# A macaron decoder block on 8 cores: feed-forward stages over pairs of token tiles, in two parts of D_FF, with a ring of 6 weight slots

**Profiler page.** How to read it: one execution, slowest core, us unless ns; L and a number is a source line. 1 busy time by engine, 2 the same in 40 slices (tenths; PEclk the granted TensorE clock), 3 DMA queues, 4 the chain that set the end, 5 groups by cost and what they waited for, 6 DMA issues and landing times.

```text
span 2389.1 us, 35614 instructions; the slowest of 8 cores (2374.6 to 2389.1 us)
## 1 busy us (share of the span) xinstructions
PE 2329.3 (97%) x11900; PEld 1098.8 (46%) x11900; DVE 801.0 (34%) x1283; ACT 778.5 (33%) x1503; POOL 342.5 (14%) x481
## 2 busy tenths in 40 slices
PE   6899999999999999999999999999999999999998
PEld 2344444444444444445444444444444444444443
DVE  2134232533324323244232533225232252342322
ACT  2126222362222533126222352223512244235221
POOL 2133111321112201122000300003000030030000
PEclk9999999999999999999999999999999999999999
DMA  9979999899899986999789755779445484444462
GB/s 184 183 113 181 187 173 172 177 218 200 161 189 197 238 199 141 216 213 286 181 173 242 217 197 163 212 194 256 148 144 196 154 244 146 133 169 141 125 236 80
DMA packets 160878, 440.74 MB, mean 184 GB/s; under 512 B 52160, under 2 KB 56384, under 8 KB 160704
## 3 DMA queue, kind: packets, MB, share of 16 engines
q0 software_dynamic: 41136, 147.38, 37.8%
q1 hardware_dynamic: 80256, 278.96, 35.5%
q10 hardware_dynamic: 39312, 12.14, 3.4%
HBM read 517.61 MB, written 58.72 MB: 241 GB/s over the span
## 4 chain that ended last, share of the span: by engine, by line
PE 87%; DMA 7%; POOL 2%; issue 1%; DVE 1%; ACT 1%; ACTq 0%; SPq 0%; POOLq 0%; DVEq 0%
PE ps L335 49%; PE ps L346 24%; PE ps L358 7%; PE ps L565 4%; DMA ring<-wf 3%; DMA ring<-scr 2%; PE ps L317 1%; DMA y<-h 1%; DMA h<-x 1%; DMA qkT<-x 1%; POOL qs L1282 1%; POOL qsin L1279 0%; POOL qsin L1280 0%; POOL qrot L1285 0%; PE ps L470 0%
## 5 line engine op out<-in xcount | busy, mean ns | idle before, releaser
L335 PE MATMUL ps<-xnT,ring 128*128 128x512 bf16 x5632 | 1243.8, 380 | 6.3 <-DMA ring<-scr 5.3
L335 PEld LDWEIGHTS ps<-xnT,ring 128*128 128x128 bf16 x5632 | 547.9, 98 | 650.5 <-issue 12.6
L346 PE MATMUL ps<-ring,actT 128*128 128x512 bf16 x2816 | 622.9, 382 | 13.6 <-DMA ring<-wf 13.3
L1012 DVE TENSOR_TENSOR actT<-silu,ps 128x512 bf16<-128x512 f32 x352 | 241.9, 687 | 1006.0 <-PE ps L335 887.7
L346 PEld LDWEIGHTS ps<-ring,actT 128*128 128x128 bf16 x2816 | 276.0, 98 | 348.2 <-issue 26.5
L744 ACT ACTIVATE silu<-ps 128x512 f32<-128x512 f32 x352 | 210.5, 598 | 682.3 <-PE ps L335 673.4
L1263 POOL DMA_DIRECT2D ring<-wf x280 | 149.6, 540 | 1288.7 <-PE ps L335 748.9
L358 PE MATMUL ps<-ring,xmT 128*128 128x512 bf16 x1280 | 289.2, 380 | 0.4 <-issue 0.4
L1020 DVE SCALAR_TENSOR_TENSOR h<-ps,h 128x512 f32<-128x512 f32 x128 | 88.3, 691 | 385.9 <-PE ps L346 385.5
L358 PEld LDWEIGHTS ps<-ring,xmT 128*128 128x128 bf16 x1280 | 123.0, 98 | 137.6 <-issue 2.2
L686 ACT ACTIVATE xnb<-h 128x1024 bf16<-128x1024 f32 x72 | 76.1, 1057 | 332.2 <-DVE h L1020 140.0
(11 more groups left out here) (75 smaller groups left out, 1142.0 us busy)
## 6 DMA issues: line engine op xcount, KB each, us to landing
ring<-scr SPq DMA_DIRECT2D x360, 512.0 KB, 4.9
ring<-wf POOLq DMA_DIRECT2D x280, 512.0 KB, 18.2
scr<-ring SPq DMA_DIRECT2D x80, 512.0 KB, 9.6
h<-x SPq DMA_DIRECT2D x32, 512.0 KB, 18.2
y<-h SPq DMA_DIRECT2D x32, 512.0 KB, 12.8
qkT<-x SPq DMA_DIRECT2D x24, 512.0 KB, 11.8
gain<-gains ACTq DMA_DIRECT2D x4, 512.0 KB, 10.5
rope<-c_rope SPq DMA_DIRECT2D x8, 256.0 KB, 5.1
```

Of the source, the lines that this page charges most:

```text
L335: r = e.matmul(out=psum[2 * (f % 2) + half][:], lhsT=w[:, half, kc, :], rhs=xnT[:, kc, :], start=(kc == 0), stop=(kc == KC - 1))
L346: r = e.matmul(out=psum[4 + tt][:], lhsT=actT[:, f, tt * 128:(tt + 1) * 128], rhs=w[:, m % 4, :], start=(f == 0), stop=(f == NF - 1))
L1012: e.tensor_tensor(out=actT[:, f, :], in0=silu_t[f % 2][:], in1=psum[2 * (f % 2) + 1][:], op=ALU.mult).then_inc(s_act, 1)
```

**Timings so far.**

| what | value |
|---|---|
| time, median of 3 runs | 2389.26 us (2387.78 to 2414.15) |
| the profiled execution | span 2389.1 us (its slowest core; the cores' spans 2374.6 to 2389.1) |
| TensorE matmul (PE) busy | 2329.3 us, 97% of the span |
| VectorE, ScalarE, GpSimd busy | 801.0, 778.5, 342.5 us |
| first gate matmul starts at | 26.23 us |
| DMA moved | 440.74 MB; the casting queue took 37.8% of 16 engines' span for 280 blocks, the SyncE queue 35.5% |
| mean granted TensorE clock, dies 0 and 1 | 0.994, 0.995 |
| x, y rows (512 KB each), us from issue to landing | 18.2, 12.8 |

**Reference program.**

```python
def swiglu(x, w1, w3, w2):
    return (silu(x @ w1) * (x @ w3)) @ w2          # w1, w3: 1024x2816, w2: 2816x1024

h = x
h = h + 0.5 * swiglu(rmsnorm(h, ffn1_norm), ffn1_w1, ffn1_w3, ffn1_w2)
proj = rmsnorm(h, mix_norm) @ w_in                 # w_in: 1024x2560
u_pool, q, k, v, g = split(proj, [512, 1024, 1536, 2048])
a = pool_mixer(u_pool, pool_w, pool_scale)         # trailing means over 2, 4, 8, 16 tokens, per-group map
b = retention(q, k, v, g, ret_norm)                # 4 heads, rope, chunks of 128, per-head norm, silu(g) gate
h = h + concat([a, b]) @ w_out                     # w_out: 1024x1024
h = h + 0.5 * swiglu(rmsnorm(h, ffn2_norm), ffn2_w1, ffn2_w3, ffn2_w2)
return rmsnorm(h, final_norm)
```

**Patch.**

- The feed-forward stages work on pairs of tiles: `xnT` and `actT` hold 1024 tokens, and a weight block, once in its slot, serves both tiles. The stream has 376 blocks where it had 640.
- D_FF is split in two parts of 12 and 10 blocks of 128. Each part runs its gates and then its down products, and its result is added to `h`, so `h` gets two additions per stage where it had one.
- The first part of the covering stage stands beside the mixer of the pair's first tile, the second beside that of the second tile.
- The ring has 6 slots instead of 11. All blocks but those of the projections are stored to the copy at their first use; the projection blocks at their second or third.
- Only norms 0 and 1 are transposed by TensorE; the other 22 by DMA transposes on ScalarE's queue.
- Eight rows of x are loaded ahead of the first stage where there were four. Several small tiles share memory; the rope table has one buffer and the load of its next part stands at the output map.

```diff
--- before.py
+++ after.py
...
 NTT = 4
+NR = 8
 KC = 8
 NF = 22
-NG = 11
+FH = (12, 10)
+F0 = (0, 12)
 H = 4
 C = 128
 EPS = 1e-6
 NSTREAM = 80
-NS = 11
-LAG = 4
+NS = 6
+LAG = 3
+SCRATCH = 4096
...
-        hbuf = [sb(f"h{i}", [128, NTT, D], F32) for i in range(2)]
+        hbuf = [sb(f"h{i}", [128, NR, D], F32) for i in range(2)]
         xnb = sb("xnb", [128, NTT, D], BF)
-        xnT = sb("xnT", [128, KC, T], BF)
+        xnT = sb("xnT", [128, KC, 2 * T], BF)
         xmT = sb("xmT", [128, KC, T], BF)
         mixT = xmT
         pooled = xmT[:, 0:4, :]
-        actT = sb("actT", [128, NF, T], BF)
+        actT = sb("actT", [128, FH[0], 2 * T], BF)
         ring = [sb(f"ring{i}", [128, 2048], BF) for i in range(NS)]
...
+        def cover(i):
+            p, half = divmod(i, 2)
+            return (p + 1, 0, half) if p < last else (last - 1, 1, half)
+
+        def unit(p, ff, f, sub):
+            return ffn_no(p, ff) * 2 * NF + 4 * (f // 2) + 2 * sub + f % 2
+
+        def units_of(half):
+            return [(f, sub) for j in range(F0[half], F0[half] + FH[half], 2) for sub in range(2) for f in (j, j + 1)]
+
+        def down_no(p, ff, half, dh, row):
+            return ffn_no(p, ff) * 32 + half * 16 + dh * 8 + row + 1
...
+        for half in range(2):
+            enqueue_gates(0, 0, half)
+            enqueue_down(0, 0, half)
+        for p in range(NP):
+            for half in range(2):
+                enqueue("in", 2 * p + half, 0, 10)
+                enqueue_gates(*cover(2 * p + half))
+                enqueue("wo", 2 * p + half, 0, 4)
+                enqueue_down(*cover(2 * p + half))
+            if p < last - 1 or p == last:
+                for half in range(2):
+                    enqueue_gates(p, 1, half)
+                    enqueue_down(p, 1, half)
...
-        stored_at = {k: min(1 + k % 4, NT - 1) for k in range(NSTREAM)}
+        stored_at = {k: 1 + k % 2 if 33 <= k < 43 else 0 for k in range(NSTREAM)}
...
         def slot_read(n):
-            st, ti, k = stream[n]
+            st, i, k = stream[n]
             if st in ("a1", "a2"):
-                return s_pa, a_idx(ti, st == "a2") * 2 * NF + 2 * k + 2
+                return s_pa, 2 * unit(i, st == "a2", k, 1) + 2
             if st in ("b1", "b2"):
-                return s_pb, a_idx(ti, st == "b2") * 8 + 4 * ((4 * k + 3) // NF) + 4
+                half, m = (0, 4 * k + 3) if k < 6 else (1, 4 * (k - 6) + 3)
+                return s_pb, down_no(i, st == "b2", half, m // FH[half], NR - 1)
             if st == "in":
-                return s_proj, ti * 20 + (7, 8, 12, 16, 20)[k // 2]
-            return s_wo, ti * 8 + 4 * (k // 2) + 4
+                return s_proj, i * 20 + (7, 8, 12, 16, 20)[k // 2]
+            return s_wo, i * 8 + 4 * (k // 2) + 4
...
-            def gate_up(ti, ff, f):
-                a = a_idx(ti, ff)
-                if f == 0:
-                    n = n2_idx(ti) if ff else n1_idx(ti)
+            def gate_up(p, ff, f, sub):
+                u = unit(p, ff, f, sub)
+                if f in F0:
+                    n = norm_no["n2" if ff else "n1", 2 * p + sub]
                     for tt in range(NTT):
                         wait_xT(e, n, tt)
-                w = need("a2" if ff else "a1", ti, f)[:].rearrange("p (a k f) -> p a k f", a=2, k=KC)
+                w = need("a2" if ff else "a1", p, f)[:].rearrange("p (a k f) -> p a k f", a=2, k=KC)
                 for half in range(2):
-                    if f >= 1 and a * NF + f >= 2:
+                    if u >= 2:
                         if half == 0:
-                            e.wait_ge(s_silu, a * NF + f - 1)
+                            e.wait_ge(s_silu, u - 1)
                         else:
-                            e.wait_ge(s_act, a * NF + f - 1)
+                            e.wait_ge(s_act, u - 1)
                     for kc in range(KC):
-                        r = e.matmul(out=psum[2 * (f % 2) + half][:], lhsT=w[:, half, kc, :],
-                                     rhs=xnT[:, kc, :], start=(kc == 0), stop=(kc == KC - 1))
+                        r = e.matmul(out=psum[2 * (u % 2) + half][:], lhsT=w[:, half, kc, :],
+                                     rhs=xnT[:, kc, sub * T:(sub + 1) * T], start=(kc == 0), stop=(kc == KC - 1))
                     r.then_inc(s_pa, 1)
 
-            def down(ti, ff, dh, tt):
-                a = a_idx(ti, ff)
-                for f in range(NF):
-                    m = dh * NF + f
-                    w = need("b2" if ff else "b1", ti, m // 4)[:].rearrange("p (a d) -> p a d", a=4)
-                    if tt == 0 and dh == 0:
-                        e.wait_ge(s_act, a * NF + f + 1)
-                    r = e.matmul(out=psum[4 + tt][:], lhsT=actT[:, f, tt * 128:(tt + 1) * 128],
-                                 rhs=w[:, m % 4, :], start=(f == 0), stop=(f == NF - 1))
-                r.then_inc(s_pb, 1)
+            def down_half(p, ff, half):
+                nf = FH[half]
+                for dh in range(2):
+                    for row in range(NR):
+                        if h_down(p, ff, half, dh, row) > 4:
+                            e.wait_ge(s_h, h_down(p, ff, half, dh, row) - 4)
+                        for f in range(nf):
+                            m = dh * nf + f
+                            w = need("b2" if ff else "b1", p, 6 * half + m // 4)[:].rearrange("p (a d) -> p a d", a=4)
+                            if dh == 0 and row in (0, NTT):
+                                e.wait_ge(s_act, unit(p, ff, F0[half] + f, row // NTT) + 1)
+                            r = e.matmul(out=psum[4 + row % 4][:], lhsT=actT[:, f, row * 128:(row + 1) * 128],
+                                         rhs=w[:, m % 4, :], start=(f == 0), stop=(f == nf - 1))
+                        r.then_inc(s_pb, 1)
 
...
+            for f, sub in units_of(0):
+                if (f, sub) == (0, 1):
                     for tt in range(NTT):
-                        wout(i, dh, tt)
-                a_end = (a_idx(i + 1, 0) + 1) * NF
-                for tt in range(NTT):
-                    e.wait_ge(s_h, h_done("wo", i, 1, tt))
-                    down(i + 1, 0, 0, tt)
-                    if not by_dma(n2_idx(i)):
-                        if tt == 0:
-                            e.wait_ge(s_silu, a_end)
-                        if tt == 1:
-                            e.wait_ge(s_act, a_end)
-                        tr(n2_idx(i), tt, 0)
-                for tt in range(NTT):
-                    e.wait_ge(s_h, h_done("b1", i + 1, 0, tt))
-                    down(i + 1, 0, 1, tt)
-                if i == last - 1:
-                    break
-                for f in range(NF):
-                    gate_up(i, 1, f)
-                    if 2 <= f < 6:
-                        if f < 4:
-                            e.wait_ge(s_h, h_done("b1", i + 1, 1, f - 2))
-                        tr(nm_idx(i + 1), f - 2, 4)
-                for dh in range(2):
-                    for tt in range(NTT):
-                        if dh == 0:
-                            if tt == 0:
-                                wait_xT(e, nm_idx(i + 1), 2)
-                            if tt == 1:
-                                wait_xT(e, nm_idx(i + 1), 3)
-                            if tt >= 2:
-                                e.wait_ge(s_h, h_done("b1", i + 1, 1, tt))
-                        else:
-                            e.wait_ge(s_h, h_done("b2", i, 0, tt))
-                        down(i, 1, dh, tt)
-                        if by_dma(n1_idx(i + 2)):
-                            continue
-                        if dh == 0 and tt == 1:
-                            e.wait_ge(s_silu, (a_idx(i, 1) + 1) * NF)
-                            tr(n1_idx(i + 2), 0, 0)
-                        if dh == 0 and tt == 2:
-                            e.wait_ge(s_act, (a_idx(i, 1) + 1) * NF)
-                            tr(n1_idx(i + 2), 1, 0)
-                        if dh == 1 and tt < 2:
-                            tr(n1_idx(i + 2), 2 + tt, 0)
-            for f in range(SPLIT):
-                gate_up(last - 1, 1, f)
-                if f >= 2:
-                    e.wait_ge(s_h, h_done("b1", last, 1, f - 2))
-                    tr(nm_idx(last), f - 2, 4)
-            tr(nm_idx(last), 2, 4)
-            tr(nm_idx(last), 3, 4)
-            projections(last, False)
-            for f in range(SPLIT, NF):
-                if f == SPLIT + 1:
-                    e.wait_ge(s_qkT, last * 4 + 4)
-                    e.wait_ge(s_st, 2 * (last * 4 + 3) + 1)
-                gate_up(last - 1, 1, f)
-                retention_piece(last, f - SPLIT)
-            for dh in range(2):
-                for tt in range(NTT):
-                    wout(last, dh, tt)
-            a_end = (a_idx(last - 1, 1) + 1) * NF
-            for tt in range(NTT):
-                e.wait_ge(s_h, h_done("wo", last, 1, tt))
-                down(last - 1, 1, 0, tt)
```

(238 more changed lines are left out.)

703 lines of the change are left out of this document (275 added, 428 removed).

**Effect.** Slower: a run takes 2.0% more time than it did.

The changed kernel takes 2446.7 us (median; its lowest execution 2440.64 us) against 2392.56 us for the kernel before in the same measurement: a ratio of 1.0205, with a 95% interval from 1.0148 to 1.0262. The ratio compares only executions in the faster of two states, in which the changed kernel took 2440.64, 2440.8 and 2446.7 us; the median counts two slow ones too. The kernel is slower by about 50 us; the interval reaches to both sides of 2%. The profiled execution spans 2439.3 us on its slowest core, against 2389.1 us before.

The account below looks back on a forecast made before the run. TensorE, busy for 97% of the span, was taken to bound the kernel. From 2389 us, 61 us were to go and 39 us to come, giving 2367 us, between 2335 and 2402; within 2% had 0.75.

Parts of the forecast that it names:

- The clock: Around a wait for weight blocks the clock dips to 0.97; without such waits it may give back 5 us.
- The transposes taken from PE: On TensorE, 416 of the 480 small transposes go, at 0.079 us each: 33 us saved.
- The waits taken away: TensorE's waits for weight blocks, 13.3 and 5.3 us, and those ahead of transposes outside the start, some 5 us, go.
- The ring of 6: First two projections wait for their fourth block: 2.3 us in five tiles, 5 us in three with casts, 26 us added.
- The way that the prediction gave for a slower kernel: Projection casts near 18 us, two 10 us stalls per such stage, lower clock: 2420 us; slower by over 2% had 0.08.
- The start, the norms ahead of projections, and the tail: Added: 5 us for the second tile's rows, 5 us for DMA transposes ahead of projections, 3 us for tail stores.

Follow-up runs that it names:

- both edits: Changed kernel with four norms ahead of the four transposes and nine ring slots, first norm's gain in all norms: ratio 0.9912 to the kernel before.

**Why the prediction was wrong.**

The forecast was 2367 us, a little faster, from 61 us removed and 39 us added; the kernel became slower by about 50 us, outside the range. The step that failed: the prediction took the additions and norms to stay hidden behind the down products, and had no term for them, nor for what it costs ScalarE to issue the transposes that TensorE gave up.

**The main cause is the order of ScalarE's instructions in the norms beside the down products, now that a down result takes about half the time.** With D_FF in parts of 12 and 10 blocks, PE makes a down result every 10 x 0.216 = 2.16 us in the second part, where a result of all 22 blocks took 4.75 us. A row of norm beside it is a loop through two engines: square and root on ScalarE (1.06 + 0.19 + 0.29 us), reciprocal and product on VectorE (0.16 + 1.28 us), issue of the DMA transpose on ScalarE (1.25 us), and then the next row; with the gaps it took 4.80 us in the trace. VectorE, which makes the additions between these rows, moved at that pace too, so the four PSUM banks filled and PE waited 37.3 us for `h`, and the gates behind waited 16.0 us for a silu that stood behind the last transposes. With nothing changed but that order (four squares and roots first, then four transposes) these waits fell to 5.9 and 2.8 us, and the ratio to the kernel before went from 1.0205 to 0.9984. The number of additions, doubled from 128 to 256, isn't the cause: it was the same in that run, and addition and norm of a row then came 2.16 us apart.

The kernel before had no such loss, for two reasons. First, its program had no such loop. Beside the down products stood the mixer's norms, whose transposes TensorE made, and the norms whose transposes ScalarE issued had them one row behind or after two rows; to issue a row's transpose directly ahead of the next row's square came with the change. Second, its results were 4.75 us apart. In a stretch with DMA transposes one issue held ScalarE for 4.88 us, two additions were late, and PE still ran the down products in one piece:

```profile
1192.61 38.15 PE L346 MATMUL ps<-ring,actT 128*128 128x512 bf16 x176
...
1196.04 4.88 ACTq L731 DMA_TRANSPOSE xnT<-xnb  x1
...
1204.49 1.28 DVE L1020 SCALAR_TENSOR_TENSOR h<-ps,h 128x512 f32<-128x512 f32 x2
```

How much each of the two is worth was not measured: no run issues the transposes row by row beside undivided down products. Where no transposes are issued, VectorE's additions (L1020) and ScalarE's squares (L686) go at PE's pace:

```profile
1221.37 0.69 DVE L1020 SCALAR_TENSOR_TENSOR h<-ps,h 128x512 f32<-128x512 f32 x1 [4.06 <-PE ps L346]
...
1222.26 1.06 ACT L686 ACTIVATE xnb<-h 128x1024 bf16<-128x1024 f32 x1 [3.21 <-DVE rstd L969]
...
1226.12 0.69 DVE L1020 SCALAR_TENSOR_TENSOR h<-ps,h 128x512 f32<-128x512 f32 x1 [2.59 <-PE ps L346]
```

These rows could have told it before the run: 4.75 us from one addition to the next, in which VectorE waited 2.6 to 4.1 us for PE and ScalarE stood idle for 3.2 us until the addition was made. To halve that interval needed the sum of the norm's row beside it, with the issue of its transpose, and the sum was not made.

**The clock.** A further 5 us was expected back from the clock. It went the other way. The stalls were followed by a lower granted clock: the slowest core's mean was 0.986 after the change against 0.992 before, and it fell most in the stretch with the longest stall behind the start (start and end, us; busy of PE, weight loads, VectorE, ScalarE and GpSimd with counts; clock; DMA share; GB/s):

```profile
240.00:300.00 60.00, 41.96 (x167) 17.01 (x168) 27.85 (x45) 15.97 (x30) 11.57 (x16) 0.83 0.52 88
```

PE was busy for 41.96 of 60 us and ran at 0.83 of full speed on the mean, and at 0.52 from 240 to 250 us, where a wait of 9.6 us ends: there it was almost all the time at the lower of its two levels. What this costs is seen in PE's busy time: 2323.3 us after the change, and 2303.1 us for the same products with the order mended and nine slots, at a mean of 0.991. About 20 us of the loss is thus products that took longer. Not all of it is the clock: with nine slots alone the clock was 0.986 as after the change, and PE was busy for 2315.9 us. As an estimate from these three, some 13 us go with the clock and some 7 us with the waits for blocks, perhaps because the ends of products before a stall are modelled. With the order alone mended the clock was 0.993.

**The transposes taken from PE** were priced at 33 us, 0.079 us each from the sum of their group. The kernel with the order mended and nine slots has 2303.1 us of PE busy at a mean clock of 0.991, the kernel before 2329.3 us at 0.992: 26.2 us, or 0.063 us each of 416. The group's own sum counts the end of each run of eight, which overlaps the products behind it: a run that starts at 1240.95 us is drawn 0.61 us long, and the products behind it start at 1241.40 us, 0.45 us after its start.

**The waits taken away**: the 13.3 and 5.3 us for weight blocks in the feed-forward stages, and the waits of TensorE's transposes behind the start, are gone as forecast.

**The ring of 6** was right in its size and in most of its mechanism: 26 us were forecast for the projections' waits for blocks, and 17.1 us for cast blocks and 11.5 us for blocks of the copy were measured, 28.6 us together. The forecast had one wait in each tile, for a block that is requested when the down part ends. For blocks of the copy that came out, with 1.9 us on the mean of six tiles where 2.3 us in five were forecast. The two tiles whose projection blocks are all cast waited three times each, 8.1 and 7.0 us together, where one wait of 5 us was forecast. With nine slots (and the first norm's gain in all norms, which pays for the memory) all waits for blocks went. That kernel was 1.0136 of the time of before, so the ring was not the main cause. The way that the prediction gave for a slower kernel was cast blocks at 18 us and two stalls of 10 us in such a stage. The stalls were several, but short: casts landed in 8.1 us at the median (9.5 and 10.7 us in those two stages), and the longest wait was 4.3 us.

**The start, the norms ahead of projections, and the tail** had 13 us. At the start PE waited 17.7 + 2.1 us after the change and some 22 us before, so the second tile's rows cost nothing. The projections waited 3.0 us for `h` and 0.6 us for the transposed rows, less than the 5 us. From the end of the last down product to the end of the span it was 8.7 us after the change and 7.2 us before, so the tail cost 1.5 us where 3 us were forecast.

Put together on the span: the idle time grew by 56.2 us. On one side are 37.3 + 16.0 + 3.0 us of waits for `h` and the silu, of which putting the four norms ahead of the four transposes took 47.6 us away, and 28.6 us of waits for blocks behind the ring. On the other are the waits of before that went: 13.3 + 5.3 us for blocks, 4.8 us ahead of transposes and 4.3 us for the rotated queries. That makes 57.2 us, 1 us from the measured growth. The busy time fell by 6.0 us, which is -26 us of transposes and some +20 us of products that took longer.

**What to carry to other kernels.**

When a stage is cut so that each result takes half the time, the work that was hidden behind one result must be summed again, as a loop through all engines in program order, and not by each engine's busy share: here VectorE was busy for 35% and ScalarE for 35% of the span, and the loop still took 4.8 us for every 2.16 us of PE. An engine that both computes for a loop and issues DMAs that wait for that loop's result should issue them after the whole batch: the reordering of a few lines was worth over 2% here. A smaller ring costs where a stage asks for several blocks at its first product while the stage before frees its own only at its end: 28.6 us of waits here, of which nine slots gave about 17 us back.

**What was not expected of the hardware.**

The issue of a DMA transpose can hold ScalarE for many times its usual length, and the longest stand where the DMA engines are full. One took 1.25 to 1.26 us at the median in all these kernels, but up to 13.2 us before the change, 7.0 us after it and 18.5 us with nine slots and the mended order. Four in a row took 5.5 us at a DMA share of 0.83 and 7.7 us at 0.53 with the order mended; three took 15.43 us at 1.20 after the change, and four took 30.15 us at 1.18 with both edits. ScalarE was busy for 0.14 us in those 30 us, so a full DMA stretch can reach PE by way of ScalarE. It need not: before the change two issues took 15.4 us at a share of 1.06, and PE was busy for all of it. What holds the issue was not tested. The line of the run with both edits (duration ns min/median/max):

```profile
L651 ACTq DMA_TRANSPOSE xnT<-xnb x56: 1231/1250/18548, 226.3 to 2114.0; - x56
```

The Trainium skill, "DMA: Bandwidth & Descriptors", section "DMA Transpose (X-bar)", says that a plain DMA transpose is issued from SyncE or ScalarE only, and that transposes from two such streams must not be in flight together. All kernels here issue theirs from ScalarE alone, so no run shows either; moving them to SyncE was not tried.

The norms placed one row at a time between silus cost ScalarE two table loads for each row. After the change there are 81 loads ahead of silus and 52 ahead of a norm's root, of 1.283 us each, where there were 41 and 15 before. The Trainium skill, "ScalarE: Activation LUTs", section "What ACT_TABLE_LOAD costs", gives about 1283 ns for the load, which the trace agrees with, and about 1380 ns more for a drain. The rows here show no such second part: after the change a root ended at 1189.63 us, the load ran for 1.28 us from 1189.65 us on, and the silu started at 1190.95 us.
